# Memory keys and values in three passes of halves, in both first-block mixers of a two-block network

**Profile.** The page is one execution under the profiler, slowest core; times in us unless marked ns, Lnnn a source line. Parts: engine busy times, 40 slices in busy tenths (PEclk is TensorE's granted clock), DMA queues, the critical chain, the costliest instruction groups (busy, mean ns, idle before and its releaser), DMA issues. The chain is left out here.

```text
span 2354.3 us, 29279 instructions
## 1 busy us (share of the span) xinstructions
PE 2210.3 (94%) x11084; PEld 1804.7 (77%) x11084; DVE 1819.5 (77%) x2179; ACT 1489.7 (63%) x1879; POOL 34.7 (1%) x53
## 2 busy tenths in 40 slices
PE   8889999899899997998999798999999999999996
PEld 6767888696678886866887567888888888888885
DVE  2578999655889997756553667888898888989897
ACT  3438888532488885533443454777787777877774
POOL 0000000000000000000000000000000000000000
PEclk9979999899799999999999898999999999999999
DMA  8269999544599986515661208998998989989892
GB/s 289 76 243 354 357 354 349 186 131 151 213 364 349 352 319 187 157 37 197 220 216 67 58 1 329 333 393 324 336 380 322 394 324 346 370 328 388 323 360 90
DMA packets 315296, 621.87 MB, mean 264 GB/s; under 512 B 13436, under 2 KB 108380, under 8 KB 315152
## 3 DMA queue, kind: packets, MB, share of 16 engines
q1 hardware_dynamic: 310848, 608.43, 72.3%
q0 software_dynamic: 3872, 11.28, 1.6%
q10 hardware_dynamic: 432, 0.23, 0.1%
HBM read 618.84 MB, written 1.06 MB: 263 GB/s over the span
## 5 line engine op out<-in xcount | busy, mean ns | idle before, releaser
L952 DVE TENSOR_TENSOR block_lo<-gu_raw,block_hi 128x1024 fp32r<-128x1024 f32 x396 | 468.7, 1221 | 56.6 <-ACT block_hi L864 49.7
L864 ACT CAST block_hi<-gu_raw 128x1024 fp32r<-128x1024 f32 x396 | 410.1, 1051 | 73.0 <-PE ps L759 39.1
L759 PE MATMUL ps<-block_hi,xe_hi 128*128 128x512 f32 x792 | 314.2, 397 | 0.6 <-DVE xe_lo L977 0.6
L759 PE MATMUL ps<-block_hi,xe_lo 128*128 128x512 f32 x792 | 309.7, 391 | 0.0
L759 PE MATMUL ps<-block_lo,xe_hi 128*128 128x512 f32 x792 | 309.2, 390 | 0.0
L1341 DVE TENSOR_TENSOR block_lo<-gu_raw,block_hi 128x1024 fp32r<-128x1024 f32 x256 | 298.6, 1219 | 9.2 <-ACT block_hi L1229 7.5
L952 DVE TENSOR_TENSOR block_lo<-dn_raw,block_hi 128x1024 fp32r<-128x1024 f32 x198 | 235.3, 1223 | 38.9 <-ACT block_hi L864 35.2
L1229 ACT CAST block_hi<-gu_raw 128x1024 fp32r<-128x1024 f32 x256 | 252.3, 1049 | 10.6 <-PE ps L1090 9.5
L864 ACT CAST block_hi<-dn_raw 128x1024 fp32r<-128x1024 f32 x198 | 203.8, 1049 | 39.3 <-PE ps L759 36.5
L1090 PE MATMUL ps<-block_hi,pair_x 128*128 128x512 f32 x512 | 205.5, 401 | 0.0
L1090 PE MATMUL ps<-block_lo,pair_x 128*128 128x512 f32 x512 | 202.2, 395 | 0.0
(11 more groups left out here) (447 smaller groups left out, 3956.3 us busy)
## 6 DMA issues: line engine op xcount, KB each, us to landing
gu_raw<-moe_w_gate SPq DMA_DIRECT2D x99, 1024.0 KB, 8.4
gu_raw<-moe_w_up SPq DMA_DIRECT2D x99, 1024.0 KB, 8.4
dn_raw<-moe_w_down SPq DMA_DIRECT2D x99, 1024.0 KB, 9.2
gu_raw<-w_gate SPq DMA_DIRECT2D x64, 1024.0 KB, 7.5
gu_raw<-w_up SPq DMA_DIRECT2D x64, 1024.0 KB, 7.5
dn_raw<-w_down SPq DMA_DIRECT2D x64, 1024.0 KB, 7.5
gu_raw<-even_w_in SPq DMA_DIRECT2D x12, 1024.0 KB, 11.0
gu_raw<-ffn_w_gate SPq DMA_DIRECT2D x11, 1024.0 KB, 5.5
```

Source lines behind the costliest of these rows:

```text
L759: mm = pe.matmul(PS[:, part, :], (B.xehi, B.xelo)[pa][e % 2][:, k, :], (B.whi, B.wlo)[pw][:, b, (k % 2) * 512:(k % 2 + 1) * 512], start=(k ...
L864: nc.scalar.copy(B.whi[:, wide_buffer(ph, block), :], src).then_inc(s.dn_hi if block[2] == 2 else s.gu_hi, 1)
L952: nc.vector.tensor_tensor(B.wlo[:, b, :], wide_raw(ph, *block)[0], B.whi[:, b, :].bitcast(F32), SUB).then_inc(s.dn_lo if block[2] == 2 els ...
```

**Old kernel.**

| what | before |
|---|---|
| median of three runs | 2358.81 us |
| profiled execution, its own time / span | 2356.7 us / 2354.3 us |
| PE, DVE, ACT busy in the span | 94%, 77%, 63% |
| mean granted TensorE clock | 0.963 of full speed |
| DMA over the span | 264 GB/s |
| M0's stage | from the start to about 131 us |
| M1's stage around the memory | about 498 to 554 us |

**Computes.**

```python
def memory_cross_attention(q, mem, w_kv):
    k, v = jnp.split(mem @ w_kv, 2, axis=-1)      # (256 x 1024) @ (1024 x 1024)
    ...
    s = jnp.einsum('bshd,bmhd->bhsm', q, k) * (XA_HEAD_DIM ** -0.5)
    o = jnp.einsum('bhsm,bmhd->bshd', jax.nn.softmax(s, axis=-1), v)

# layer 0 (M0): z = x @ w_in_a; tok = spatial_gating(gelu(z[..., :1024])); q = z[..., 1024:]
# layer 1 (M1): z = x @ w_in_b; tok = short_conv_mixer(z[..., :1536]);     q = z[..., 1536:]
xa = memory_cross_attention(q, mem, w_kv[i])
o = jnp.concatenate([tok, xa], axis=-1) @ w_out[i]
x = layer_norm(ALPHA * x + o, ln1_g[i], ln1_b[i])
```

**Modification.**

- The transposed memory becomes `mem_hi` and `mem_lo` (four casts of ScalarE, four subtractions of VectorE) instead of one f32 copy of which each engine did a half.
- All pieces of M0 and M1 are split, keys and values too. M0's keys go pass by pass (`pe_first_piece`), the other pieces quarter by quarter.
- In M0, the first three quarters of the values' halves are made ahead of the copies of x out of PSUM, the fourth behind them. The first load brings the keys' first four row blocks, then the others in two.
- In M1, the halves of the keys are made after the first part of the convolution (product and first tap), then comes the second part (two taps and last product), then the halves of the values. The gain and bias of x (`dve_gain_bias`) move behind the keys.
- The first piece of w_out in M1 is now made into halves after the values' halves, and ahead of the take of the values.

```diff
             if ph.ln == 0 and k == 0:
-                sp.dma_start(dst[:, :, 0:half], src[:, :, 0:half]).then_inc(sem("keys_in"), 16)
-                for r in (slice(0, 4), slice(4, 8)):
-                    sp.dma_start(dst[:, r, half:cols], src[:, r, half:cols]).then_inc(s.gu_in[ph.slots[k]], 16)
+                sp.dma_start(dst[:, 0:4, :], src[:, 0:4, :]).then_inc(sem("keys_in"), 16)
+                for r in (slice(4, 6), slice(6, 8)):
+                    sp.dma_start(dst[:, r, :], src[:, r, :]).then_inc(s.gu_in[ph.slots[k]], 16)
...
-            pe_.wait_ge(sem("memT"), 2 * (r + 1))
             if not sgu:
+                pe_.wait_ge(sem("mem_lo"), 4 * (r + 1))
                 for k in (2, 3):
                     pe_piece(pe_, ph, k, (x_hi, x_lo), turned=True)
-            pe_piece(pe_, ph, kv_at, memT, turned=True)
-            if sgu:
+                pe_piece(pe_, ph, kv_at, (mem_hi, mem_lo), turned=True, made_=(sem("mem_lo"), 4 * r))
+            else:
+                pe_first_piece(pe_, ph, (mem_hi, mem_lo), turned=True, made_=(sem("mem_hi"), sem("mem_lo"), 0))
                 turns[0][0](pe_)
-            pe_piece(pe_, ph, kv_at + 1, memT, turned=False)
+            pe_piece(pe_, ph, kv_at + 1, (mem_hi, mem_lo), turned=False, made_=(sem("mem_lo"), 4 * r))
...
         def act(act_):
             def turned_mem():
                 act_.wait_ge(sem("mem_turned"), r + 1)
-                SC.copy(memT[:, 0:4, :], PS[:, 4:6, :].rearrange("p b (k c) -> p (b k) c", c=S)).then_inc(sem("memT"), 1)
+                for q in range(4):
+                    SC.copy(mem_hi[:, 2 * q:2 * q + 2, :], two(PS[:, 4 + q, :])).then_inc(sem("mem_hi"), 1)
...
             if sgu:
                 turned_mem()
+                act_piece(act_, ph, 0)
+                act_piece(act_, ph, 1, (0, 1, 2))
                 turns[0][1](act_)
+                act_piece(act_, ph, 1, (3,))
                 act_.wait_ge(s.xT_ready, 2)
                 act_halve(ph, 0, B.xT, x_hi)
+                keys()
                 act_piece(act_, ph, 2)
-                keys_values()
+                values()
...
-            act_piece(act_, ph, out_at)
-            act_take(act_, ph, q_at, lambda b0, b1: SC.copy(qT[:, 0:2, :], two(b0)))
-            if not sgu:
-                keys_values()
+            if sgu:
+                act_piece(act_, ph, out_at)
+                act_take(act_, ph, q_at, lambda b0, b1: SC.copy(qT[:, 0:2, :], two(b0)))
+            else:
+                act_piece(act_, ph, 4)
+                act_take(act_, ph, q_at, lambda b0, b1: SC.copy(qT[:, 0:2, :], two(b0)))
+                act_piece(act_, ph, 5)
+                keys()
+                act_piece(act_, ph, out_at)
+                values()
...
         def dve(dve_):
             def turned_mem():
-                dve_.wait_ge(sem("mem_turned"), r + 1)
-                V.tensor_copy(memT[:, 4:8, :], PS[:, 6:8, :].rearrange("p b (k c) -> p (b k) c", c=S)).then_inc(sem("memT"), 1)
+                for q in range(4):
+                    dve_.wait_ge(sem("mem_hi"), 4 * r + q + 1)
+                    V.tensor_tensor(mem_lo[:, 2 * q:2 * q + 2, :], two(PS[:, 4 + q, :]),
+                                    mem_hi[:, 2 * q:2 * q + 2, :].bitcast(F32), SUB).then_inc(sem("mem_lo"), 1)
...
             if sgu:
+                dve_piece(dve_, ph, 0)
                 turned_mem()
+                dve_piece(dve_, ph, 1, (0, 1, 2))
                 turns[0][2](dve_)
+                dve_piece(dve_, ph, 1, (3,))
                 dve_halve(dve_, ph, 0, B.xT, (x_hi, x_lo))
+                keys()
                 dve_piece(dve_, ph, 2)
-                keys_values()
-                dve_gain_bias(dve_, ph)
+                values()
...
                 lk(ins)
+                dve_piece(dve_, ph, 4)
+                dve_take(dve_, ph, q_at, lambda b0, b1: V.tensor_copy(qT[:, 2:4, :], two(b1)))
                 for w in (1, 2):
...
                 V.tensor_tensor(cat[:, 0:4, :], tmp[:], cx[0][:], MUL).then_inc(sem("convolved"), 1)
-                dve_gain_bias(dve_, ph)
-            dve_piece(dve_, ph, out_at)
+                dve_piece(dve_, ph, 5)
             if sgu:
+                dve_piece(dve_, ph, out_at)
                 dve_take(dve_, ph, q_at, lambda b0, b1: V.tensor_copy(qT[:, 2:4, :], two(b1)))
             else:
-                keys_values()
+                keys()
+                dve_gain_bias(dve_, ph)
+                dve_piece(dve_, ph, out_at)
+                values()
...
-              range(2, 7) if i == 0 else (0, 1, 2, 3, 6, 7), r=state["m"], own=1 - i)
+              range(7) if i == 0 else range(8), r=state["m"], own=1 - i)
```

More of the change, by code:

```diff
@@ L1983, in weights, with pe_piece @@
         return B.gu[ph.slots[k]][:].rearrange("p k c -> p (k c)")[:, 0:kd * cols].rearrange("p (k c) -> p k c", k=kd)
-    def pe_piece(pe, ph, k, xt, turned, all_read=False):
+    def pe_piece(pe, ph, k, xt, turned, all_read=False, made_=None):
         p = ph.p0 + k
[L1988 to L1993, removed]
+        cols = ph.pieces[k][2]
         back = 0 if all_read else 1 if ph.kind == "even" and k < 6 else 3
@@ L1997, in pe_piece @@
         b = piece_bank(ph, k)
[L1998 to L2031, removed]
@@ new lines, in pe_piece @@
+        first = 4 * (ph.s0 + ph.split.index(k))
+        v = ph.v0 + (k >= len(ph.pieces) - 2)
+        lo_made, base_ = made_ or (sem("xT_lo"), 4 * v)
+        for q in range(4):
+            pe.wait_ge(s.piece_lo, first + q + 1)
+            pe.wait_ge(lo_made, base_ + q + 1)
+            for kk in (2 * q, 2 * q + 1):
+                for n, (pa, pw) in enumerate(PASSES):
+                    act_, w_ = xt[pa], (B.mhi, B.mlo)[pw]
+                    new = kk == 0 and n == 0
+                    if turned:
+                        for c in range(cols // P):
+                            mm = pe.matmul(PS[:, b + c // 2, (c % 2) * S:(c % 2 + 1) * S],
+                                           w_[:, kk, c * P:(c + 1) * P], act_[:, kk, :],
+                                           start=(new and c % 2 == 0), stop=False, skip_group_check=True)
+                    else:
+                        for t in range(NT):
+                            mm = pe.matmul(PS[:, b + t, 0:cols], act_[:, kk, t * P:(t + 1) * P],
+                                           w_[:, kk, 0:cols], start=new, stop=False, skip_group_check=True)
+            if q < 3:
+                mm.then_inc(s.piece_used, 1)
@@ L2032, in pe_piece, with pe_first_piece @@
         mm.then_inc(s.proj, 1)
-    def pe_first_piece(pe, ph, xt, turned, all_read=False):
+    def pe_first_piece(pe, ph, xt, turned, all_read=False, made_=None):
+        hi_made, lo_made, base_ = made_ or (sem("xT_hi"), sem("xT_lo"), 4 * ph.v0)
         p = ph.p0
@@ L2047, in pe_first_piece @@
                     pe.wait_ge(s.piece_hi, first + q + 1)
-                    pe.wait_ge(sem("xT_hi"), 4 * ph.v0 + q + 1)
+                    pe.wait_ge(hi_made, base_ + q + 1)
                 elif n == 1:
@@ L2051, in pe_first_piece @@
                 else:
-                    pe.wait_ge(sem("xT_lo"), 4 * ph.v0 + q + 1)
+                    pe.wait_ge(lo_made, base_ + q + 1)
                 for kk in (2 * q, 2 * q + 1):
@@ L2071, in act_piece @@
         cols = ph.pieces[k][2]
-        act.wait_ge(s.gu_in[ph.slots[k]], ph.gu_need[k])
+        if ph.p0 + k:
+            act.wait_ge(s.gu_in[ph.slots[k]], ph.gu_need[k])
         for q in quarters:
+            if ph.p0 + k == 0:
+                wait(act, *((sem("keys_in"), 16) if q < 2 else (s.gu_in[ph.slots[k]], ph.gu_need[k])))
             if q < 3:
@@ L2255, in first_mixer @@
         mem = mb(f"mem{T}", [P, NT, D])
-        memT = mb(f"memT{T}", [P, KD, S])
+        mem_hi = mb(f"mem_hi{T}", [P, KD, S], F32R)
+        mem_lo = mb(f"mem_lo{T}", [P, KD, S], F32R, offset=arena)
         at_kT = cursor[0]
@@ L2275, in first_mixer @@
             tmp = mb("conv_t", [P, 4, S])
-        x_hi = mb(f"x_hi{T}", [P, KD, S], F32R, offset=arena if sgu else at_kT)
+        x_hi = mb(f"x_hi{T}", [P, KD, S], F32R, offset=cursor[0] if sgu else at_kT)
         if sgu:
@@ L2366, in turned_mem, with keys, values @@
                 act_.wait_ge(sem("mem_turned"), r + 1)
-                SC.copy(memT[:, 0:4, :], PS[:, 4:6, :].rearrange("p b (k c) -> p (b k) c", c=S)).then_inc(sem("memT"), 1)
-            def keys_values():
+                for q in range(4):
+                    SC.copy(mem_hi[:, 2 * q:2 * q + 2, :], two(PS[:, 4 + q, :])).then_inc(sem("mem_hi"), 1)
+            def keys():
                 act_take(act_, ph, kv_at, lambda b0, b1: SC.copy(kT[:, 0:2, :], two(b0)))
+            def values():
                 act_take(act_, ph, kv_at + 1, lambda b0, b1: SC.copy(vm[:, 0, :], b0))
@@ L2442, in dve @@
             else:
-                dve_take(dve_, ph, q_at, lambda b0, b1: V.tensor_copy(qT[:, 2:4, :], two(b1)))
                 all_taken(dve_, ph, 3)
```

**Outcome.** The kernel needs nearly the same time, 0.22% more.

The changed kernel takes 2363.97 us, the median of 20 runs (2359.04 to 2365.93), against 2359.01 us (2354.94 to 2362.68, 20 runs) for the kernel before. The ratio is 1.0022 with a 95% interval of 1.0016 to 1.0028, so it is slower by 3.8 to 6.6 us.

A forecast was written before the change was run, and what follows sets the result against it. Where the change acts, TensorE was taken as the limit. M0's 3.4 us and M1's 1.4 us summed to 4.8 us less, giving 2354.0 us, between 2349.5 and 2358.5.

The forecast's parts named there:

- Three passes of halves cost 11.3 us where an f32 product costs 13.9: M1's keys and values on TensorE: two split pieces take 22.6 us instead of 27.5, removing 4.9 us of work.
- M1 keeps 1.4 us: In M1, 4.9 us less TensorE work, partly given back by the memory's halves and a later take, leaves 1.4 us.
- the one for the memory's halves: In M1, four casts and four subtractions replace one copy; ScalarE and TensorE begin the next piece about 1.2 us later.
- the one at the end: At M1's end, w_out's last cast and subtraction delay VectorE's take of the values, and so the attention, by 2.3 us.
- M0 keeps 3.4 us: In M0, keys ending earlier and values 2.6 us shorter start the next piece 2.6 to 4.2 us earlier, likeliest 3.4.
- The expert phases behind follow the mixers and keep the gain: The expert phases after M0 and M1 keep the mixers' gain, so the whole kernel is 4.8 us less.
- The strongest way to a slower kernel, half clock in the longer stalls, 2362 us: TensorE's clock falls in longer stalls: M0's keys at half speed, M1's stalls some 4 us more, ending at 2362 us.

**Why the prediction was wrong.**

Forecast were 2354.0 us, a range of 2349.5 to 2358.5, and a kernel that is faster or unchanged; slower by over 0.2% had a chance of 0.09. Measured were 2363.97 us, 1.0022 of the kernel before. The main cause of the measured outcome is time of TensorE at half clock behind waits, most of it in work that the change does not touch. The number that shows it: when the last three waits of the two expert phases E0 and E1 were filled with idle matmuls, in both kernels alike, the ratio of the changed kernel to the kernel before went from 1.0022 to 0.9980, while the kernel before with the same idle matmuls came to 0.9987. The loss of 5 us was gone: compared directly, the changed kernel was then the faster by 3.9 us on the mean of twelve runs each.

Step by step:

- *Three passes of halves cost 11.3 us where an f32 product costs 13.9: right.* On TensorE, M1's keys and values took 11.5 and 11.4 us, together 22.9 from the keys' start to the values' end where it was 27.7 us: 4.8 us less, 4.9 forecast. The take of the values came 3.4 us earlier than before.
- *M1 keeps 1.4 us: right, 1.3 us in the pair of traces.* Of the two prices, the one for the memory's halves was 1.0 us (the wait for the next piece grew from 3.50 to 4.54 us; 1.2 forecast), and the one at the end was as forecast: the values waited for w_out's last cast and subtraction, and TensorE's wait behind the values grew from 0.83 to 3.04 us. With the values taken first the wait was 0.83 us again.
- *M0 keeps 3.4 us: 2.1 us in the pair of traces, about 3.3 over all traces, so not refuted.* The keys came out slower than forecast. Their first pass took 6.76 us against 4.0 for each of the others, since TensorE was paced by ScalarE's casts of about 1 us and was itself slow: the casts were done at 16.3 us, and the pass went on to 20.1. The keys ended at 27.95 us; the forecast was 25.5 to 27. But traces with the same code in M0 differ among themselves. M0's first addition into x began at 117.5, 118.1 and 118.4 us in the three kernels with M0 as before, and at 112.9, 114.9, 115.3 and 115.7 in the four with M0 changed and nothing added to it; the two means lie 3.3 us apart. Part of the spread is there from the start: TensorE's first work, which waits for the memory to be loaded, began between 6.5 and 7.5 us.
- *"The expert phases behind follow the mixers and keep the gain": the step that failed.* With 3.4 us of lead at the values, the changed kernel had 1.3 us at the end of M1, was 0.5 us late in E1 at 890 us, 7.5 us late at 920 us and, after winning and losing some 2 to 3 us in later stages, 8.2 us late at the end of its trace. The work was the same, the clock was not: 0.92 against 1.00 from the values to M1's end, and 0.84 against 0.91 at E1's end. Sixteen small matmuls behind a wait of 1.9 us took 1.97 us in one trace and 3.44 in the other.
- *The strongest way to a slower kernel, half clock in the longer stalls, 2362 us.* It had the right kind of cause and looked at the change's own stalls alone, so that its time lies near the measured one is in part luck. Those gave half-clock time too: in all four traces with the wait of 3.04 us the logits behind it were slow (2.58 to 3.75 us for eight matmuls), in the four traces with 0.83 us none were (1.97 us). With the values taken ahead of w_out's last quarter, M1 ended 3.2 us earlier than in the changed kernel; 1.4 us of that were won in the work behind the take, where the half clock had been, the rest by the order. The whole kernel won 2.4 us by it (from 0.4 us slower to 5.1 faster) and stayed at 1.0012 of the kernel before.

M0's part alone measured 1.0001 and M1's part alone 1.0018 of the kernel before. So the loss comes mainly with M1's part, although by its own work M1's part gains. M0's part, which was 2.3 us ahead at M1's logits in its trace, brought nothing measurable at the end.

The clock differs in many runs and not only in the two traced ones. All 20 runs of the changed kernel had a mean granted clock of 0.956 to 0.960. Of the 52 runs of the kernel before that stood beside the later kernels, none had less than 0.960: 27 had 0.963 or 0.964 and took 2354.8 to 2358.0 us, 21 had 0.960 or 0.961 and took 2359.2 to 2364.5 us, and four lay between. So one and the same program gets more half-clock time in one run than in the next, and the changed one gets more on the mean.

The pair of traces overstates one place. The kernel before kept its clock behind the first waits at E1's end in its one trace, while the five other kernels without idle matmuls there had a mean clock of 0.81 to 0.86 in that stretch, against 0.91. The 7.0 us that the changed kernel loses there between its trace and that of the kernel before (33.6 us against 26.6 from the end of the first of those waits to the first addition into x) are one execution against another. The medians of the kernel before beside the three sets of kernels were 2359.0, 2357.4 and 2361.3 us, so the ratios to it are compared here, not the medians.

TensorE's clock falling behind waits is known: the Trainium skill, "TensorE: Matmul & The Clock Gate", section "HAM oscillation — how this bites in real kernels", says that a wait between bursts of matmuls can throttle the engine so that the next burst starts cold. This case's traces agree (1.05 us for a pair of matmuls after a wait of 2.04 us, 0.63 us at full clock), and they add that a wait of the same length may be followed by either.

What stays open: which of the waits costs which kernel how much on the mean of many runs, as each kernel was traced once; and why the changed kernel gets more half-clock time on the mean. At least in part it falls anew in each run, as the spread of one program's runs shows; whether moving the work within the program also decides it is not shown. The kernel with four idle matmuls early in M0, which took 3.6 us, came 2.6 us behind the changed kernel, too near to the plain delay to tell. Filling the wait behind M1's values was not tried.

**What to carry to other kernels.**

A lead won early need not arrive at the end: where TensorE has many waits of 2 to 3 us, each may or may not be followed by half clock, from kernel to kernel and from run to run. So before a change worth 0.2% is judged, lay the granted clock of both traces side by side, stage by stage, and count what the unchanged stages gained or lost; and look at the mean clock of all runs, since one trace can come from either end of a spread of 10 us. Where such a wait can't be shortened, idle matmuls can fill it: at E1's end they cost 2.8 us against a trace with the clock up, and saved 2.8 to 4.2 us against the five with the clock down. They did not make the kernel before steadier as a whole: its runs still spread from 2351.6 to 2361.4 us.

When a pair of half buffers is shared, what is cast last stands in front of the next take: put the take that TensorE waits for ahead of the last quarter.

**What the runs showed of the hardware.**

- Half clock behind a wait isn't a matter of the wait's length alone. Behind 1.9 us the same 16 matmuls took 1.97 and 3.44 us in two traces, behind 2.67 us 1.97 and 3.40 us.
- Behind M1's values it was: full clock after 0.83 us in four traces of four, work slowed by half clock (2.58 to 3.75 us where 1.97 is full speed) after 3.04 us in four of four.
- Thirteen idle matmuls at each of the ends of E0 and E1 were worth 3.1 us to one kernel and 9.9 us to another that differs from it only in M0 and M1, over 300 us before E1's end.
- The same program's mean granted clock went from 0.960 to 0.964 over 52 runs, and its time from 2364.5 to 2354.8 us.
- An f32 matmul of 512 columns took 0.9 us (3.6 us for four, at full clock), and the timeline counts it as two rows.
